# One transpose instead of four for the meta probabilities, a shorter filler at the start, and row gathers with a bound

## The diff under test

Four things change.

- Attention: the meta probabilities are normalised into a buffer of their own (`prob_m`, four slots of 16 side by side) and turned by one transpose into 64 partitions. VectorE then writes `p_tm` as 64 partitions by 512 columns, multiplied by a 0/1 constant that keeps for each slot `t` its own 16 rows. `v_meta` holds the meta values four times (`v_rep`) to match.
- Start: 20 filler transposes instead of 40.
- Start: ScalarE makes the meta part of `u_hi` before it squares x tile 4; VectorE scales the meta columns before it makes the low half of the first weight block.
- Experts: `xg` is zeroed once, and the gather has a bounds check at SEQ - 1, by which rows with an index above it are passed over.

```diff
-            keep_warm(WARM)
+            keep_warm(WARM // 2)
...
             pe.wait_ge(zeroed, 1)
-            nc.tensor.transpose(bk(5)[0:META, 0:P], z[:, ZV, PAD:CHUNK], ident).then_inc(vm_turned, 1)
+            pe.wait_ge(vrep_ready, 1)
+            nc.tensor.transpose(bk(5)[0:NQT * META, 0:P], v_rep[:].rearrange("p t m -> p (t m)"), ident).then_inc(vm_turned, 1)
...
                 for t in range(NQT):
                     nc.tensor.transpose(bk(2)[:, t * P:(t + 1) * P], prob[:, s, t, 0:2 * CHUNK], ident)
-                    last = nc.tensor.transpose(bk(3)[0:META, t * P:(t + 1) * P], prob[:, s, t, 2 * CHUNK:KEYS], ident)
-                last.then_inc(p_turned, 1)
+                nc.tensor.transpose(bk(3)[0:NQT * META, 0:P], prob_m[:, s, :, :].rearrange("p t m -> p (t m)"), ident).then_inc(p_turned, 1)
...
-            square_x(4)
             act.wait_ge(params_in, 16)
             act.wait_ge(meta_ready, 1)
             fn(u_hi[:, :, 0:META], meta_g[:], ACT.Copy).then_inc(meta_hi_ready, 1)
+            square_x(4)
...
-            keep_lo(0, 0)
             dve.wait_ge(params_in, 16)
             dve.wait_ge(meta_turned, 1)
             v.tensor_tensor(meta_g[:], bk(2)[:, 0:KT * META].rearrange("p (k n) -> p k n", k=KT),
                             bc(par[:, G_A:G_A + KT], 2, META), ALU.mult).then_inc(meta_ready, 1)
+            keep_lo(0, 0)
...
+            dve.wait_ge(proj_read0, NPROJ)
+            v.tensor_copy(v_rep[:], bc(z[:, ZV, PAD:CHUNK], 1, NQT)).then_inc(vrep_ready, 1)
...
                 dve.wait_ge(rsum, f + 1)
+                v.tensor_tensor(prob_m[:, s, :, :], prob[:, s, :, 2 * CHUNK:KEYS], bc(softs[:, s, 6, :], 2, META), ALU.mult)
                 for t in range(NQT):
-                    last = v.tensor_scalar(prob[:, s, t, :], prob[:, s, t, :], softs[:, s, 6, t:t + 1], None, ALU.mult)
+                    last = v.tensor_scalar(prob[:, s, t, 0:2 * CHUNK], prob[:, s, t, 0:2 * CHUNK], softs[:, s, 6, t:t + 1], None,
+                                           ALU.mult)
...
-                v.tensor_copy(p_tm[0:META, s, :], bk(3)[0:META, :]).then_inc(ptm_ready, 1)
+                v.tensor_tensor(p_tm[0:NQT * META, s, :].rearrange("p (t q) -> p t q", t=NQT), bc(bk(3)[0:NQT * META, 0:P], 1, NQT),
+                                bc(cst[0:NQT * META, C_SLOT:C_SLOT + NQT], 2, P), ALU.mult).then_inc(ptm_ready, 1)
...
+            pool.wait_ge(wo_done, TT)
+            g.memset(xg[:], 0.0).then_inc(xg_zeroed, 1)
+            pool.wait_ge(xg_zeroed, 1)
             pool.wait_ge(idx_ready, 1)
...
                 g.indirect_dma_start(xg[:, s, :], None, u2_d.ap(),
-                                     bass.IndirectOffsetOnAxis(ap=idx_s[:, s:s + 1], axis=0)).then_inc(xg_in[s], 16)
+                                     bass.IndirectOffsetOnAxis(ap=idx_s[:, s:s + 1], axis=0),
+                                     bounds_check=SEQ - 1, oob_is_err=False).then_inc(xg_in[s], 16)
```

More of the change, by code:

```diff
@@ L88 @@
 C_DUMP = 814
-NCONST = 816
+C_SLOT = 816
+NCONST = 820
 G_A, G_B, G_PS, G_SINK, G_RB = 0, 8, 34, 38, 42
@@ L154, in build @@
         v_meta = at("v_meta", [P, P], F32, T0 + 17664)
+        v_rep = at("v_rep", [P, NQT, META], F32, C0 + 15104)
+        prob_m = at("prob_m", [P, 2, NQT, META], F32, C0 + 15360)
         p_t = at("p_t", [P, 2, NQT * P], F32, T0 + 18176)
@@ L288, in build @@
             sem("idx_ready"), sem("cols_ready"), sem("rows_ready"), sem("plan_ready"))
-        idx_copied = sem("idx_copied")
+        idx_copied, xg_zeroed = sem("idx_copied"), sem("xg_zeroed")
         tab_empty, tab_init, slots_ready, tab_written, tab_in = (
@@ L303, in build @@
         out_stored, eps_set = sem("out_stored"), sem("eps_set")
-        meta_ready = sem("meta_ready")
+        meta_ready, vrep_ready = sem("meta_ready"), sem("vrep_ready")
         meta_scaled = sem("meta_scaled")
@@ L862, in _ @@
             act.wait_ge(vm_turned, 1)
-            fn(v_meta[0:META, :], bk(5)[0:META, 0:P], ACT.Copy).then_inc(vm_ready, 1)
+            fn(v_meta[0:NQT * META, :], bk(5)[0:NQT * META, 0:P], ACT.Copy).then_inc(vm_ready, 1)
             def copy_v(f, s):
@@ L1150, in _ @@
             v.memset(v_meta[:], 0.0)
-            v.memset(p_tm[:], 0.0)
+            v.memset(p_tm[NQT * META:P, :, :], 0.0)
             v.tensor_scalar(negsink[:], par[:, G_SINK:G_SINK + NQT], -1.0, None, ALU.mult).then_inc(zeroed, 1)
@@ L1162, in _ @@
             pairs(dve, NPROJ, read_proj)
+            dve.wait_ge(proj_read0, NPROJ)
+            v.tensor_copy(v_rep[:], bc(z[:, ZV, PAD:CHUNK], 1, NQT)).then_inc(vrep_ready, 1)
+            dve.wait_ge(consts_in, 16)
             dve.wait_ge(bias_in, 12 * 16)
@@ L1642, in constants @@
     c[:, C_DUMP] = SEQ + p
+    c[:, C_SLOT:C_SLOT + NQT] = p[:, None] // META == np.arange(NQT)[None]
     return c
```

## The program it belongs to

```python
def _swa_sink_attention(q, k, v, sinks, rel_bias):
    ...
    kb = _band(k...)          # keys of a chunk: 16 meta tokens, the chunk before, the chunk itself
    vb = _band(v...)
    scores = jnp.einsum('bcqkgd,bcskd->bckgqs', qc, kb) * (HEAD_DIM ** -0.5) + bias
    probs = jax.nn.softmax(jnp.concatenate([scores, sink], axis=-1), axis=-1)[..., :-1]
    out = jnp.einsum('bckgqs,bcskd->bcqkgd', probs, vb)
    ...

def _hier_moe(u, ...):        # 1024 tokens, 4 groups of 4 experts, 2 experts for each token
    ...
    hg = jnp.einsum('nd,edf->nef', t, w_gate)
    hu = jnp.einsum('nd,edf->nef', t, w_up)
    h = jax.nn.silu(hg) * hu * gates[:, :, None]
    y = jnp.einsum('nef,efd->nd', h, w_down)
```

## Baseline

| what | value |
|---|---|
| time, median of 3 (lowest to highest) | 900.04 us (899.79 to 902.28) |
| the profiled execution, its own time | 899.34 us |
| its span, first to last instruction | 897.5 us |
| PE busy | 823.5 us (92%) |
| DVE, ACT, POOL busy | 440.0, 401.2, 199.5 us |
| mean granted TensorE clock | 0.967 |
| chain that ended last, by engine | PE 79%, DMA 8%, DVE 6%, ACT 3% |
| the same, DMA of expert weights (`ew_raw<-w_gu`) | 4% |
| scatters of expert tiles (L1602) | 24 |
| HBM read, written | 108.88 MB, 35.31 MB |

### Profiler output for the unedited kernel

How to read it: one execution, slowest core, us unless ns; L and a number is a source line. 1 busy time by engine, 2 the same in 40 slices (tenths; PEclk the granted TensorE clock), 3 DMA queues, 4 the chain that set the end, 5 groups by cost and what they waited for, 6 DMA issues and landing times.

```text
span 897.5 us, 14455 instructions
## 1 busy us (share of the span) xinstructions
PE 823.5 (92%) x4193; PEld 684.2 (76%) x4194; DVE 440.0 (49%) x865; ACT 401.2 (45%) x664; POOL 199.5 (22%) x264
## 2 busy tenths in 40 slices
PE   6999998999999999999997999986999899999930
PEld 6899997777787777578876888875877788787820
DVE  6512213333342433235547656666668555668516
ACT  7311114555465545311115333353567556657624
POOL 0127803101011100000000011113334434454220
PEclk9999999999999999999999999978999999999975
DMA  8231010212121121284433523316799999989759
GB/s 317 34 104 45 30 66 24 85 56 94 47 93 70 70 72 68 102 317 148 140 117 113 222 105 108 118 54 234 223 309 370 319 264 267 352 255 342 222 97 371
DMA packets 40816, 144.61 MB, mean 161 GB/s; under 512 B 5184, under 2 KB 5568, under 8 KB 40784
## 3 DMA queue, kind: packets, MB, share of 16 engines
q1 hardware_dynamic: 28096, 100.53, 30.0%
q0 software_dynamic: 8208, 26.89, 13.1%
q10 hardware_dynamic: 4480, 16.78, 5.1%
HBM read 108.88 MB, written 35.31 MB: 161 GB/s over the span
## 4 chain that ended last, share of the span: by engine, by line
PE 79%; DMA 8%; DVE 6%; ACT 3%; issue 2%; ACTq 0%; DVEq 0%; SPq 0%; POOL 0%; POOLq 0%
PE bank L448 14%; PE bank L449 14%; PE bank L450 14%; PE bank L723 5%; PE bank L725 5%; PE bank L724 5%; DMA ew_raw<-w_gu 4%; PE bank L642 4%; PE bank L644 3%; PE bank L643 3%; DMA acc_scratch<-y_sb,dest_s 2%; PE bank L541 2%; PE bank L717 2%; PE bank L661 2%; ACT ew_hi L979 1%
## 5 line engine op out<-in xcount | busy, mean ns | idle before, releaser
L448 PE MATMUL bank<-u_hi,w_hi 128*128 128x512 f32 (+2 forms) x496 | 182.1, 367 | 2.3 <-ACT sig L890 2.3
L449 PE MATMUL bank<-u_lo,w_hi 128*128 128x512 f32 (+2 forms) x496 | 179.1, 361 | 0.0
L450 PE MATMUL bank<-u_hi,w_lo 128*128 128x512 f32 (+2 forms) x496 | 177.9, 359 | 0.0
L1413 DVE TENSOR_TENSOR ew_lo<-ew_raw,ew_hi 128x1024 f32 (+1 forms) x96 | 112.8, 1223 | 39.6 <-ACT ew_hi L979 39.1
L979 ACT ACTIVATE ew_hi<-ew_raw 128x1024 f32 (+1 forms) x96 | 96.0, 1055 | 39.6 <-PE bank L725 27.2
L1089 DVE TENSOR_TENSOR w_lo<-raw,w_hi 128x1024 fp32r<-128x1024 f32 x34 | 48.5, 1426 | 118.1 <-ACT w_hi L796 118.1
L448 PEld LDWEIGHTS bank<-u_hi,w_hi 128*128 128x128 f32 x496 | 93.4, 188 | 13.9 <-issue 3.1
L450 PEld LDWEIGHTS bank<-u_hi,w_lo 128*128 128x128 f32 x496 | 93.7, 189 | 11.3
L449 PEld LDWEIGHTS bank<-u_lo,w_hi 128*128 128x128 f32 x496 | 93.7, 189 | 10.0
L723 PE MATMUL bank<-ew_hi,x_hi 128*128 x192 | 78.9, 411 | 5.2 <-DVE x_lo L1417 4.8
L725 PE MATMUL bank<-ew_hi,x_lo 128*128 x192 | 77.0, 401 | 0.0
(11 more groups left out here) (247 smaller groups left out, 1536.1 us busy)
## 6 DMA issues: line engine op xcount, KB each, us to landing
ew_raw<-w_gu SPq DMA_DIRECT2D x64, 512.0 KB, 8.0
raw<-w_seq SPq DMA_DIRECT2D x34, 512.0 KB, 3.3
ew_raw<-w_d SPq DMA_DIRECT2D x32, 512.0 KB, 7.3
sig_scratch<-sig ACTq DMA_DIRECT2D x16, 512.0 KB, 2.6
sig<-sig_scratch ACTq DMA_DIRECT2D x8, 1024.0 KB, 5.1
acc_scratch<-h SPq DMA_DIRECT2D x9, 512.0 KB, 2.6
u_scratch<-u SPq DMA_DIRECT2D x9, 512.0 KB, 2.9
x_in<-x SPq DMA_DIRECT2D x8, 512.0 KB, 6.8
```

Of the source, the lines that this page charges most:

```text
L448: mm(dst, wh, hi[:, cols], start=first, stop=False)
L449: mm(dst, wh, lo[:, cols], start=False, stop=False)
L450: return mm(dst, wl, hi[:, cols], start=False, stop=last_)
L1413: v.tensor_tensor(w[1], ew_raw[:, c, :], w[0].bitcast(F32), ALU.subtract).then_inc(ew_lo_ready, 1)
```

## A guess before measuring

TensorE was taken to limit the attention, TensorE and the DMA in turn the experts. The sum 5.3 - 0.2 + 5.0 - 1.0 + 0.3 = 9.4 us less gave 890.6 us, between 885 and 896.

## Measured

Run time went down by 0.68%.

| | before | changed |
|---|---|---|
| median (lowest to highest), 6 runs each | 900.13 us (898.16 to 902.28) | 894.98 us (892.48 to 897.54) |
| ratio, 95% interval | | 0.9932 (0.991 to 0.9955) |
| profiled execution, its time and its span | 899.34 us, 897.5 us | 894.54 us, 892.7 us |
| PE busy | 823.5 us | 812.6 us |
| chain, DMA of `ew_raw<-w_gu` | 4% | 3% |

The kernel became faster, by 5.2 us in the medians; the ratio says 6.1 us, with an interval of 4.1 to 8.1 us. In a later set of runs the same kernel took 895.36 us against 901.31, again a ratio of 0.9932. The kernel before took 901.37 us in the set to which most of the experiments belong, so experiments are compared by their ratios.

The account below looks back on a forecast made before the run.

Parts of the forecast that it names:

- Three transposes less in each attention step: Attention, limited by TensorE: dropping three transposes of 0.11 us gives back 0.33 us per step, 5.3 us over 16 steps.
- VectorE's extra work: Attention: the meta probability product and wider copy fit into VectorE's idle time, perhaps costing 0.2 us at the stage's start.
- A third of the gathered rows passed over: Experts: 1024 of 3072 gathered rows fall away, so TensorE waits less for weights; 5 us back expected.
- The full 12 us of transfer: Experts: the 4.2 MB no longer gathered, at 340 GB/s; counts only where TensorE waits for weights.
- a slow preparation of the gathers: Experts, rival: GpSimd takes 1 us more on each of 24 bounded gathers in the chain; about 915 us, slower given 0.06.
- The start: 20 fillers instead of 40: First stage: TensorE pauses before the transposes of x, runs them and the first matmuls slowly; 1.0 us lost.
- the reordering: First stage: the meta columns come sooner, which gives back 0.3 us.
- the zeroing of the gather buffer: Sort stage: zeroing the buffer lies under the sort; no cost entered in the sum.

## Looking back

### Why the prediction was right, and which of its terms were off

The kernel became faster by 5.2 us in the medians (6.1 by the ratio, 0.9932) and took 894.98 us, inside the range of 885 to 896 us, near its upper end. The forecast was 890.6 us, a gain of 9.4: the direction and both sources were right, the size was too large.

**The main causes are two, and in the times they are of like size.** With the merged transposes alone the kernel took 897.32 us against 901.37 (ratio 0.9951, 0.9933 to 0.9969, 4.4 us less); with the bound on the gathers alone 897.94 us (ratio 0.9952, 0.9932 to 0.9972, 4.3 us less). The shorter start alone changed nothing that the times show. Below, eight traces are used: of the kernel before, of the changed kernel twice, and of five kernels with parts of the change.

**Three transposes less in each attention step.** The step was that TensorE limits the attention, so that dropping three transposes of 0.11 us each gives back 0.33 us in each of 16 steps, 5.3 us, less 0.2 us at the start. The mechanism held, for 14 of the steps. They went from 14.34 to 14.01 us, and TensorE stayed busy for 199.88 of 200 us. The transpose of a 16-column block had cost as much as one of 128 columns: before, they started 0.11 us after one another alike. VectorE's extra work (0.22 us for `prob_m`, and an unchanged 0.67 us for the wider copy) lay in its idle time. In the first two steps TensorE waits for other engines, in the first for 2.3 us before the change and 2.7 us after it, and what the transposes gave back went mostly into these waits. From the scores of the third step, where this is past, to the end of the attention the traces have 211.3 us in two kernels with the old transposes and 206.5 to 206.6 us in all five with the merged ones. So this term was 4.8 us, where 5.1 were forecast.

The first pair of traces shows 6.2 us in this stage. The other 1.5 us are TensorE's clock and not the transposes: after that wait in the first step the clock fell in six of the eight traces, but in neither of the two of the whole changed kernel. The matmuls behind it then started 0.43 us after one another instead of 0.23, and the first step took 20.6 to 20.8 us in the six and 19.2 us in the two. Whether that is chance is open. The windows of that stretch, before and then changed (the last three numbers are granted clock, DMA share, GB/s):

```profile
160.00:165.00 5.00, 5.00 (x20) 3.77 (x20) 1.23 (x1) 0.00 (x0) 0.00 (x0) 0.83 0.45 158
```

```profile
160.00:165.00 5.00, 5.00 (x25) 3.70 (x26) 1.23 (x1) 1.06 (x1) 0.00 (x0) 1.00 0.51 187
```

**A third of the gathered rows passed over.** The forecast was 5 us, all of it as waits of TensorE on weights. The gain is real: besides the run with the bound alone, taking the bound out of the changed kernel brought it from 895.36 back to 899.71 us, 4.6 us by the ratios. The experts' stage, from the first rounding of a gathered tile to the last three scatters, averages 239.5 us in four traces with the bound and 242.2 us in three without it, 2.6 us less. So the term was mis-sized by 0.4 to 2.4 us, and its reason was only partly right. In those means TensorE's idle time fell by 0.8 us (14.4 to 13.6), and its busy time by 1.8 us (227.8 to 225.9). The waits for weights themselves came to only 3.9 to 5.9 us without the bound, and to 3.0 to 4.5 us with it. What shrank most clearly is the longest of them: 2.2 to 2.3 us in all four traces without the bound, 1.1 to 1.6 us in the four with it. The full 12 us of transfer could never come back, as TensorE was idle for only 13.6 us of that stage before, 4.8 of them at the two first tiles, where it waits for `x_lo` and not for weights.

The rest of the bound's gain is granted clock. TensorE was busy for 225.4 to 225.6 us of the stage in the three traces in which its clock fell neither at the second tile nor after the longest wait for weights, for 227.1 to 227.5 us in the three with one such fall, and for 228.65 us in the kernel before, which had both. After a 2.2 us wait for weights the clock fell in three of four traces (0.83, 0.93 and 0.83 in the 10 us that hold the next tile), after the shorter one in one of four (0.86). That the shorter wait keeps the clock up is argued from this, not shown by an experiment, and it is not all: three of the four traces without the bound had the fall at the second tile too and none of the four with it, though the wait of TensorE there was 2.1 us in all eight. The stretch of the second tile, in the kernel before and then with the bound alone:

```profile
620.00:630.00 10.00, 7.71 (x32) 5.90 (x31) 5.53 (x6) 4.63 (x6) 1.37 (x3) 0.83 0.59 200
```

```profile
622.00:632.00 10.00, 7.71 (x39) 6.09 (x38) 5.53 (x6) 4.64 (x6) 1.42 (x3) 1.00 0.49 170
```

The clock that each run lists says the same beyond the traces: its mean was 0.9699 over the 12 runs with the bound alone against 0.9680 over 35 of the kernel before, and 0.9662 over 6 runs of the changed kernel against 0.9634 over 12 without its bound. A stretch at the lower of the two levels takes about twice its time (0.43 us for 0.23 above), so a thousandth of the mean clock is worth about 0.9 us of these 900; by this estimate 1.7 and 2.5 us, about half of what the bound is worth, are clock.

**The rival, a slow preparation of the gathers, came true in part and cost nothing.** It was that GpSimd would take 1 us longer for each of 24 gathers, in the chain. With the bound five or six of the 24 did take 2.1 us instead of 1.0, and the others 0.05 us more; only GpSimd's work in the stage grew by it, as the chain that ended last holds 0% of GpSimd before and after. Before and changed (busy us in all, mean ns of one):

```profile
L1591 POOL DMA_INDIRECT xg<-u_scratch,idx_s x24 | 25.2, 1049 | 7.8 <-POOL spare L1582 6.7 <-issue 0.2
```

```profile
L1603 POOL DMA_INDIRECT xg<-u_scratch,idx_s x24 | 32.7, 1361 | 12.2 <-POOL spare L1594 11.4 <-issue 0.6
```

The 915 us named for this rival take off all 9.4 us of the forecast gains; with the attention's 5.3 us alone, as its sentence has it, 24 us more would have been 919 us.

**The start: 20 fillers instead of 40.** The forecast was that TensorE pauses, runs the first transposes of x slowly and loses 1.0 us, less 0.3 us from the reordering. The pause and the slow transposes came as said: 16 transposes took 2.58 us in the changed kernel's second trace, and 20 took 4.05 us in the first, with a granted clock of 0.50 from 15 to 17 us, where 16 had taken 1.96. From the first filler to the first scores four kernels with 20 fillers took 139.04 to 140.63 us and four with 40 took 139.20 to 139.38, on average 0.5 us more with 20. Times do not resolve this: the start alone gave a ratio of 0.9999 (0.9976 to 1.0021), and the changed kernel with 40 fillers 0.9933, the same as with 20. The first trace of the changed kernel lost another 1.2 us because the constants landed late, at 7.15 us; in the six experiments they landed at 6.03 to 6.46 us, three of them with the new start, so that is no effect of the change.

**What the sum did not hold: the sort stage.** It was taken as fixed, with the zeroing of the gather buffer hidden under it. The zeroing is hidden: 1.82 us of GpSimd, with 8.65 us of waiting after it. But the stage grew from 22.60 to 24.68 us in the first pair. In the kernel before and the changed kernel these are the 16 routing matmuls and the 20 fillers after them:

```profile
592.40 1.93 PE L661 MATMUL bank<-w_r,h_t 128*128 128x20 f32 x16 [0.83 <-ACT h_t L963]
594.17 3.58 PE L433 MATMUL bank<-cst 128*128 128x128 f32 x20
```

```profile
587.66 3.57 PE L664 MATMUL bank<-w_r,h_t 128*128 128x20 f32 x16 [0.83 <-ACT h_t L966]
...
591.07 3.97 PE L436 MATMUL bank<-cst 128*128 128x128 f32 x20
```

Windows of that stretch, before and then changed:

```profile
587.00:592.00 5.00, 3.15 (x18) 2.21 (x16) 2.47 (x8) 2.07 (x5) 1.94 (x2) 1.00 0.16 63
592.00:597.00 5.00, 4.60 (x34) 4.63 (x35) 3.17 (x18) 1.69 (x3) 0.61 (x1) 0.82 0.19 68
597.00:602.00 5.00, 4.58 (x22) 4.18 (x21) 4.39 (x21) 3.77 (x7) 0.00 (x0) 0.50 0.28 108
```

```profile
587.00:592.00 5.00, 4.33 (x21) 4.37 (x22) 1.84 (x9) 1.95 (x3) 2.42 (x2) 0.55 0.26 91
592.00:597.00 5.00, 4.96 (x34) 4.72 (x33) 4.44 (x22) 1.85 (x5) 0.00 (x0) 0.76 0.00 0
597.00:602.00 5.00, 3.19 (x27) 2.71 (x25) 3.91 (x17) 4.41 (x5) 1.44 (x3) 1.00 0.26 107
```

TensorE is thinly used there, and in both kernels its clock falls to the lower of its two levels, 0.50 of full speed. Before, it fell under the 20 fillers after the routing matmuls; after, it fell already under the routing matmuls, on which the whole chain of the sort waits, and they took 1.64 us longer. It fell once more near the end of the changed kernel's stage (0.53 from 601.94 to 604.44 us), where four matmuls and ten fillers that lie in the chain took 3.29 us against 1.80. The low clock was not free before either: ten fillers in the middle of the stage took 2.21 us of the chain. The end of the stage in the chain that ended last, before and then changed:

```profile
608.40 0.71 PE bank L674 x4
609.12 1.09 PE bank L433 x10
```

```profile
604.92 1.23 PE bank L677 x4
606.14 2.06 PE bank L436 x10
```

The five traces with the merged transposes have this stage at 24.4 us on average, two without (the kernel before and the bound alone) at 22.60 and 23.84 us, so 1.2 us more. No run shows that the merged transposes are its cause; what the traces show is at which clock the work of the stage was met. The Trainium skill, in "TensorE: Matmul & The Clock Gate", Part 1 on the clock gate, says that the lower level is the default to which the engine returns when idle, that the gate has only these two levels, and that the moment of the switch differs from run to run. The traces agree: 0.50 and 1.00 are the ends of what the windows show, and the first transposes of the same changed kernel ran at two different paces in its two traces.

**The sum with measured terms.** By the means of the stages the attention gives 5.3 us (232.0 to 226.7; 4.8 of it the transposes, the rest clock), the experts 2.6, and the sort, the start and stage C (pooling branch and output) take 1.2, 0.5 and 0.5: 5.7 us less. The ratio says 6.1 us, 4.1 to 8.1, which holds that. Of the 3.7 us by which the forecast exceeds this sum, 2.4 are the gathers, 1.2 the sort and 0.5 stage C, for which no trace shows a cause; the attention and the start came out 0.2 us better each. The time came out inside its range, but the sum had no term for the clock, which moved the first attention step, the sort and the experts by 1 to 2 us each: so much of the closeness is luck. **Open stays** whether the parts hinder each other: alone, attention and gathers give 4.4 and 4.3 us, 8.7 in all, and together 6.1, with each figure uncertain by about 2 us. Attention with the new start, without the bound (ratio 0.9983), was also slower than attention alone (0.9951), though the start alone cost nothing measurable; the mean clock of its runs was lower too, 0.9634 against 0.9668.

### What to carry to other kernels

- Where TensorE is full, a transpose of 16 columns costs what one of 128 costs (0.11 us here), so small blocks are put side by side and turned once, and the unwanted parts masked out by an engine that has room. It pays only in the steps in which TensorE is the limit, 14 of 16 here.
- Bytes taken off a full DMA are not worth their transfer time: here 4.2 MB, 12 us at full rate, brought 2.6 to 4.6 us. Look first at how long the waits for the data are in all, here 3.9 to 5.9 us.
- A stage of small dependent matmuls is run at whichever clock TensorE happens to have (16 routing matmuls took 1.93 to 3.58 us); leave some 1 to 2 us of room for it in any sum under 1%.

### What the runs showed of the hardware that was not expected

- A row passed over by the bound is all but free for the DMA. The software queue kept its 8208 packets, but 1024 of them shrank from 4096 to 4 bytes. The packet records of the traces have these and the other 4-byte packets at 10 to 12 ns each, where a dropped row had taken about 160 ns (an estimate from the sums of the 4096-byte packets, in four traces with the bound and four without). The queue's share of the DMA engines' time fell from 12.9 to 13.1% in the four kernels without the bound to 11.8 to 12.1% in the four with it, by 8%, while its bytes fell by 16% (26.89 to 22.70 MB): a gathered row had taken less than the 4096-byte packets on average (0.27 to 0.28 us without the bound), which include the rows that the scatters add. The Trainium skill, in "DMA: Bandwidth & Descriptors", Specifications, puts 512 B as the least transfer for full rate; the packets below it here agree, as a 4-byte packet takes a fifteenth or so of the time of a gathered row for a thousandth of its bytes.
- The bound costs GpSimd something. Most gathers took 1.03 to 1.12 us with it against 0.98 to 1.03 us without (1.17 for the first), but five or six of 24 took 2.1 us in each of the four traces with the bound, where without it at most two went above 1.2 us.
